# Three slots instead of four for the late conditioning weights of a two-layer streaming encoder

**Trace summary.** How to read it: one execution, slowest core, us unless ns; L and a number is a source line. 1 busy time by engine, 2 the same in 40 slices (tenths; PEclk the granted TensorE clock), 3 DMA queues, 4 the chain that set the end, 5 groups by cost and what they waited for, 6 DMA issues and landing times. The chain is left out here.

```text
span 3184.7 us, 44361 instructions
## 1 busy us (share of the span) xinstructions
PE 2946.9 (93%) x16977; PEld 2577.3 (81%) x16977; DVE 1511.3 (47%) x2633; ACT 927.5 (29%) x1881; POOL 366.2 (11%) x388
## 2 busy tenths in 40 slices
PE   7999999988999999999959886698979999999996
PEld 3467567687999999999748476486969999999995
DVE  1023566435553443435432799563265525445354
ACT  1113343222420220202122577565034202112112
POOL 0000000000111111111000000472001111111110
PEclk8998889889999999999979998898999999999998
DMA  8440000010111111111011142302001111111111
GB/s 333 134 137 1 21 7 1 1 53 27 37 42 48 47 43 50 39 54 37 30 39 69 65 150 89 86 8 81 27 27 53 38 55 44 42 47 42 51 40 57
DMA packets 50395, 179.45 MB, mean 56 GB/s; under 512 B 6088, under 2 KB 12808, under 8 KB 45096
## 3 DMA queue, kind: packets, MB, share of 16 engines
q1 hardware_dynamic: 47904, 173.85, 16.6%
q10 hardware_dynamic: 2344, 3.61, 0.6%
HBM read 163.31 MB, written 13.51 MB: 56 GB/s over the span
## 5 line engine op out<-in xcount | busy, mean ns | idle before, releaser
L647 PE MATMUL ps<-t_hh,t_wh 128*128 128x352 f32 x2112 | 685.2, 324 | 12.1 <-DVE t_hl L426 12.1
L647 PE MATMUL ps<-t_hl,t_wh 128*128 128x352 f32 x2112 | 680.0, 322 | 0.0
L647 PE MATMUL ps<-t_hh,t_wlo 128*128 128x352 f32 x2112 | 679.5, 322 | 0.0
L756 DVE TENSOR_TENSOR t_wlo<-t_wraw,t_wh 128x1024 fp32r<-128x1024 f32 (+2 forms) x152 | 164.7, 1085 | 766.5 <-POOL t_wh L624 766.5
L647 PEld LDWEIGHTS ps<-t_hh,t_wh 128*128 128x128 f32 x2112 | 398.6, 189 | 13.5 <-DVE t_hl L426 13.2
L647 PEld LDWEIGHTS ps<-t_hl,t_wh 128*128 128x128 f32 x2112 | 399.3, 189 | 0.2
L647 PEld LDWEIGHTS ps<-t_hh,t_wlo 128*128 128x128 f32 x2112 | 398.4, 189 | 0.0
L731 ACT ACTIVATE t_u<-ps 128x320 f32<-128x320 f32 (+1 forms) x352 | 122.9, 389 | 921.2 <-PE ps L647 863.0
L647 PE MATMUL ps<-t_sh,t_wh 128*128 128x352 f32 x1056 | 341.5, 323 | 2.2 <-DVE t_xT L831 1.8
L647 PE MATMUL ps<-t_sh,t_wlo 128*128 128x352 f32 x1056 | 340.8, 323 | 0.0
L647 PE MATMUL ps<-t_sl,t_wh 128*128 128x352 f32 x1056 | 340.8, 323 | 0.0
(11 more groups left out here) (289 smaller groups left out, 4616.3 us busy)
## 6 DMA issues: line engine op xcount, KB each, us to landing
t_wraw<-in_wfi SPq DMA_DIRECT2D x88, 512.0 KB, 3.6
t_wada<-in_wada SPq DMA_DIRECT2D x32, 1024.0 KB, 6.5
t_bdsa<-in_wada SPq DMA_DIRECT2D x32, 512.0 KB, 6.7
t_wraw<-in_wfo SPq DMA_DIRECT2D x32, 384.0 KB, 3.2
t_wraw<-in_wfo SPq DMA_DIRECT2D x32, 320.0 KB, 2.9
t_bdsa<-in_wo SPq DMA_DIRECT2D x15, 512.0 KB, 8.4
t_xT<-in_xT SPq DMA_DIRECT2D x1, 4224.0 KB, 20.0
x_scratch<-t_xT SPq DMA_DIRECT2D x1, 4224.0 KB, 17.4
```

The source lines that it names most:

```text
L647: mm = nc.tensor.matmul(ps[:, bank, 0:NT], w[:, b, k], x[:, slots[k], cols], start=k == n == 0, stop=k == total - 1 and n == 2)
L756: nc.vector.tensor_tensor(wlo[:, b, 0:k], raw[:, b, 0:k], wh[:, b, 0:k].bitcast(F32), ALU.subtract) \
```

**Starting point.**

| | us |
|---|---|
| median of three | 3181.74 (3179.45 to 3186.88) |
| the profiled execution's own time | 3186.88 |
| its span in the trace | 3184.7 |
| TensorE busy in the span | 2946.9 (93%) |
| VectorE / ScalarE / GpSimd busy | 1511.3 / 927.5 / 366.2 |
| last ScalarE eviction of a late tile starts | 1977.48 |
| search ends on VectorE | about 1993.7 |
| the four bias loads are issued by SyncE | from 1986.71 |
| next stage starts | 2009.8 |

**Computes.**

```python
def trunk(x, c, past, W):
    for l in range(DEPTH):
        mod = (jax.nn.silu(c) @ W['w_ada'][l] + W['b_ada'][l])[:, None, :]
        sh_m, sc_m, g_m, sh_f, sc_f, g_f = jnp.split(mod, 6, axis=-1)
        h = x * (1 + sc_m) + sh_m
        if l % 2 == 0:
            out, lat, kpe, sk, sv = mix_even(h, pos, past, past_len, l // 2, W)
        else:
            out, dk, dv, di = mix_odd(h, pos, past, l // 2, W)
        x = layer_norm(DN_ALPHA * x + g_m * out, W['ln_mix_g'][l], W['ln_mix_b'][l])
        h = x * (1 + sc_f) + sh_f
        ...

def mix_odd(h, pos, past, j, W):
    z = h @ W['w_in_odd'][j]                 # q, k, v, indexer q, indexer k, indexer weights
    ...
    score = jnp.einsum('bqhk,bqh->bqk', jax.nn.relu(dots), wi)
    _, idx = lax.top_k(score, topk)          # topk = 256, then attention over the selected keys
```

**Modification.** The number of slots for quarters, `NB`, goes from four to three, and `rows` moves from `ki` into the space of the fourth slot. The waits and issues follow from `NB`: the slot of a quarter is its number modulo `NB`, and a load waits for quarter `q - NB`.

```diff
         late_chunks = range(ADA_EARLY, ADA_ALL)
-        QUARTERS, NB, QK = 4, 4, KT // 4
+        QUARTERS, NB, QK = 4, 3, KT // 4
         room = qi.rearrange("p a n -> p (a n)")
         wada = room[:, 0:NB * QK * ADA_W].rearrange("p (u k m) -> p u k m", u=NB, k=QK)
-        rows = ki[:, TP:TP + PAST].rearrange("p (u m) -> p u m", u=2)
+        rows = room[:, NB * QK * ADA_W:(NB * QK + 2) * ADA_W].rearrange("p (u m) -> p u m", u=2)
         ada_loaded = [m.sem(f"o_wada_loaded{u}") for u in range(NB)]
```

**Effect.** Run time went up by 0.97%.

The changed kernel took 3211.18 us (median of six, 3207.34 to 3213.68) against 3180.59 us before (six, 3170.93 to 3186.88): a ratio of 1.0097, 95% interval 1.0079 to 1.0114. It is slower by about 31 us, outside the predicted range of 3184 to 3204. The profiled execution has a span of 3209.6 us against 3184.7, 24.9 us more.

The account below looks back on a forecast made before the run. VectorE's binary search was taken to set the pace in the odd layer's late tiles. Subtractions 5, then about 6 us late, plus 3 us over six turns, gave 3182 + 9 = 3191 us, range 3184 to 3204.

Parts of the forecast that it names:

- What the change does to the waits: Late tiles: fourth quarter requested only once TensorE has used the chunk's first; next tile's weights queue behind on SyncE, 1810.87 to about 1822.2.
- The first delay: First late tile: about 4 us of landing and 1.2 us of cast move VectorE's subtraction from 1822.44 to about 1827.5, 5 us late.
- The whole predicted sum: Late tiles: first subtraction 5 us late, the next about 6, then six turns add 3 us; all 9 us reach the end.
- VectorE has no slack, and the bias load passes the delay on: End of the stage: the bias load waits for ScalarE's last eviction, so all 9 us of delay reach the kernel's end.
- nearly absorbed: TensorE's chunk lasts about 5.1 us instead of 1.9: 3.2 us more against 3.04 us of idle time per tile.
- a turn would be 17.7 us: Late tiles' loop, subtraction through eviction, token groups, first quarter, landing and cast: about 17.7 us against a mean of 17.3.
- The slow case that was named: Late tiles' weights share DMA engines with neighbouring quarters, land after 6 us; each turn grows 2 us, time past 3200 us.
- Moving `rows`: Moving `rows` to the free fourth slot was said to cost nothing, with no arithmetic added or removed.

**Why the prediction was right in direction and wrong in size.**

Main cause: with three slots the fourth quarter of each chunk of `w_ada` can be requested only after TensorE has multiplied the first, so TensorE stands still for 3.0 to 3.6 us in the middle of each of eight chunks, and the tile behind the stop mostly starts at half clock. One turn of the loop (a chunk, a tile of projection and 0.9 us for the last chunk's result) takes TensorE 20.2 us, where VectorE's search had set 17.3. The first tile weights come 6.0 us late, and seven turns of 2.9 us more follow: 26.6 us. The stage grew from 200.8 to 227.5 us, and the kernel from 3180.6 to 3211.2 us. With that stop left in and the tile weights issued ahead of the blocked quarter, so that they came in time, the kernel still took 3204.9 us against 3177.7.

- **What the change does to the waits: right.** It was predicted that a chunk's fourth quarter would be requested one chunk later than before, that TensorE would stop for it, and that the tile weights, issued in order behind it on SyncE, would come late. All three are in the trace: TensorE idle for 3.31 us until the quarter's DMA, the first such weights issued at 1822.16 (about 1822.2 predicted, 1810.87 before).
- **The first delay: right, and 1 us short.** VectorE's first subtraction was put 5 us late, with about 4 us for the landing of the weights; it moved from 1822.44 to 1828.46, 6.0 us, since GpSimd's cast could start only 5.2 us after their request. The second was put 6 us late and was 10.6 (1839.24 to 1849.83): here the longer turns begin. With four slots and only the weights held back, the kernel took 3189.5 us against 3177.7, so late weights alone cost 12 us. The whole predicted sum was 9 us.
- **VectorE has no slack, and the bias load passes the delay on: right.** The last subtraction is 26.6 us late and the next stage starts 26.6 us late.
- **The step that failed: TensorE's stop would be "nearly absorbed" by its idle time, and a turn would be 17.7 us.** The turn was 20.2 us, and TensorE's own. The idle time had been taken as 3.04 us per tile, from one row; over the eight tiles behind the chunks it was 0 to 3.07 us, 1.7 on average, against a chunk that took 4.3 us more. The 2.5 us by which the turn was missed have two parts. The chunk: 5.1 us were put for it, and it took 6.2 us (1862.44 to 1868.65), since the fourth quarter's data were there 4.1 us after its request, not the least landing of 3.3 us, and its own matmuls then took 1.0 us. The tile: at full clock one takes 11.6 us, and with 5.1 and 0.9 us beside it a turn would be 17.6 us, as predicted; from 1868.65 to 1881.78 it took 13.1 us, because its first 3.75 us ran at a granted clock of 0.56 (of 2.4 GHz). The predicted sum had no term for the clock.
- **How much the clock was worth.** With 18 matmuls, whose result nobody reads, in the stop the granted clock stayed at 1.00, the turn was 18.6 us and the kernel took 3196.0 us, against 3207.9 us for the three-slot kernel on the same chip (with `rows` in its old place): 12 of the 30 us. One turn of the changed kernel shows it without any edit: the tile after the chunk at 1882.66 ran at full clock, and its turn was 18.66 us. The Trainium skill, "TensorE: Matmul & The Clock Gate", section "HAM oscillation — how this bites in real kernels", tells of a matmul loop in which each wait for a DMA lets the clock fall, so that every pass starts slow; this trace agrees for seven passes of eight.
- **The kernel before had the same falls of the clock, and they cost nothing that shows.** In two of its eight late tiles TensorE, idle for 2.98 and 3.07 us, went on slow (granted clock 0.65 and 0.62 over 3.7 us). VectorE's subtractions waited for nothing all the same, and in the tiles that followed TensorE waited for ScalarE only 0.64 and 0.62 us: the slower clock had used up idle time. The changed kernel has none left to use. The stop took all of it, and the 1.5 us of the slower clock came on top.
- **The two delays do not add up.** The stop alone costs 27 us, late weights alone 12, both together 30. Once TensorE's turn sets the pace, late weights delay only the first tile (6.0 us). Ahead of the blocked quarter they spared that delay, but the fourth quarter was then waited for up to 3.9 us and the turn was 20.6 us instead of 20.2, which gave half of it back.
- **The slow case that was named** (weights land after 6 us, each turn 2 us longer, past 3200 us) came closer in size, with the wrong agent. Putting the weights ahead of the blocked quarter left the time at 3204.9 us against 3207.9. Moving `rows` was rightly priced at nothing: with three slots and `rows` put back, the kernel lost 30.2 us on its chip, where the whole change lost 30.6.

**What to carry to other kernels.**

A ring of buffers one slot shorter than the burst that is consumed at once turns a load made a whole round ahead into one with its full latency in view, in every round; count slots against the burst, not against the mean rate. The Trainium skill, "DMA: Bandwidth & Descriptors", section "Rules for kernel authors", advises to issue a DMA early and to wait for it late; here the change from early to late cost 3.3 us of TensorE's time per chunk, and 1.5 us more by the clock in most turns. When a stop on TensorE is weighed against its idle time, take that idle time over all turns and not from one row, price the work behind the stop at the lower clock as well, and compare whole turns of each engine: this one passed from VectorE (17.3 us) to TensorE (20.2 us).

**What the runs showed of the hardware.**

Nearly equal idle times were followed by either clock: in the changed kernel, after 3.34 us of idle the tile ran at 1.00, and after 3.31 us it started at 0.56; before the change 3.04 us were followed by full clock and 3.07 us by 0.62. In 3.17 us, 18 matmuls in the gap kept the clock at 1.00 in all of the four stretches shown.
